# Norm tiles evacuated by VectorE, ready-scaled, with the sum of squares behind ScalarE and the queue order around them shifted: a two-block transformer kernel on one core

## The chip, the cores and the metric

One core of a Trainium2 chip. The metric is the device time of one launch in microseconds (us), the median of several runs. The profile is one execution of the program; its engines are PE (TensorE), DVE (VectorE), ACT (ScalarE), POOL (GpSimd) and SP (the queue that issues most transfers).

## The reference

Input `x` is 512 tokens by 1024 features, float32. The first block:

```
h    = rms_norm(x, norm_g);  proj = h @ w_in
dq, dk, dv, dz, nq, nkv, nz, ng = split(proj)
dq, dk   = rms_norm per 64-wide head (gains diff_q_norm_g, diff_k_norm_g)
nq       = rms_norm per head (nsa_q_norm_g);  k_slc, k_win, kc likewise (nsa_k_norm_g)
o_diff   = differential attention(dq, dk, dv) with ALiBi, gated by silu(dz)
o_nsa    = gated sum of compressed, selected and windowed attention (nq, kc, k_slc, k_win), gated by silu(nz)
x        = x + concat(o_diff, o_nsa) @ w_out
```

The second block (short convolution, top-k sparse attention, gates, feed-forward, final norm) is not touched. A per-head RMS norm divides by `sqrt(mean(q*q) + eps)`. In the kernel `q` is `r*u`, with `u` the raw product `(g*x) @ w` in PSUM and `r = 1/sqrt(mean(x*x)+eps)` of the token (`rbc` holds `r`, the same in all 128 rows).

## The kernel before, in words

The kernel is written engine by engine, each engine with its own in-order instruction queue, and semaphores between them. A planner (the first part of `build`) makes one list, `plan`, of entries such as `matmuls`, `evacuate`, `sums`, `roots`, `finish`; each engine walks that list and issues what concerns it. `later(n, do)` puts an entry n ticks further on, and there is one tick after every piece of projection (4 of the 8 k-tiles of one 128-row tile: 12 matmuls, since each float32 product is made of three fp32r products: high*high, high*low, low*high). So the plan fixes the order inside each queue; it fixes no time.

Weights come in units of 256 columns. Per unit, ACT writes the high part `w_hi` (L1121), POOL the low part `w_lo` (L1030), PE multiplies (L1913). The program begins with idle matmuls on zeros (L2130), then `head()` (L2157): the first two units at once, `dq` tiles 0 and 1 in banks 0 and 1 and two `cmp` tiles in banks 2 and 3, with k outermost, k = 0 to 7. In the last k, PE also sums the squares of x over the features (L2144, L2146), ACT takes the root (L1110, L1111) and DVE the reciprocals (L1429, L1431).

The tiles of kind `dq`, `dk`, `nq`, `kd` are the norm tiles (four, four, four and two, in pairs). For each:

- ACT squares the bank into a scratch row of `L` (L1151 to L1154; with the halves crossed where the index is odd);
- DVE adds `eps_rows` (eps times the token's mean square, L1450) and then evacuates bank times gain into the destination (L1453);
- `sums`: PE sums the squares of a pair over each head with a block matrix of ones (L1954);
- `roots`: ACT takes four half-tile roots (L1196, L1197);
- `finish`: DVE takes one reciprocal per tile (L1517), POOL multiplies the tile by it (L1040).

A bank is free for its next tile once the tile is evacuated (`ve_evac`); the first tile of the third unit, `dk` 0, takes bank 0 and so waits for `dq` 0. The plan of the start of the kernel before is:

```
head, high pieces 0-3 of unit 2, evacuate dq0, dq1, cmp0, cmp1,
matmuls dk0 (k 0-3), small_arrays, matmuls dk0 (k 4-7), evacuate dk0, sums(dq0,dq1),
matmuls dk1 (k 0-3), roots(dq0,dq1), matmuls dk1 (k 4-7), evacuate dk1, finish(dq0), finish(dq1),
hidden 0 (two halves), sums(dk0,dk1), matmuls dq2 (k 0-3), roots(dk0,dk1), turn_hidden 0, ...
```

The same pattern repeats for dq2/dq3 and dk2/dk3 with `hidden` 1 behind them, then for nq0/nq1, nq2/nq3 and kd0/kd1. `hidden` (L2077) is the first matmul of the compression network; DVE copies its rows (L1781) and `turn_hidden` (L2088) transposes them. `cmp_scores` (L2122) are the scores of compressed attention; DVE evaluates them in `compressed` (L1662 to L1668). Attention itself starts at 165.8 us with L1972. The DVE evacuation of a `cmp` tile is six instructions (L1484, L1485, L1493).

The set-up of small arrays (gains times ALiBi steps, halved biases, lambda's dot products, the causal distances) sits at the end of DVE's `head()` (L1417 to L1426), ahead of the reciprocals.

Of the kernel before, what the change touches and what calls it, by code (L numbers as in the profile page):

```python
# [55 lines left out]
def shape_constants():  # L56

    p = np.arange(P)[:, None]
    x = np.arange(T)[None, :]
    dist = (T - P) + p - x  # L60
    mask = np.where(dist < 0, BIG, 0.0)
    ones = np.kron(np.eye(2), np.ones((DH, DH)) / DH)
    c = np.arange(32)[None, None, :]
    t = np.arange(P)[:, None, None] + P * np.arange(NT)[None, :, None]
    ok = (c * CMP_STRIDE + CMP_BLOCK - 1 <= t) & (c < NCMP)
    steps = [np.where(p < DH, 2.0 ** (2 * g + 1), 2.0 ** (2 * g + 2)) for g in range(NSA_HEADS // 2)]
    steps += [np.full((P, 1), 4.0 ** (h + 1)) for h in range(DIFF_HEADS)]
    const = np.concatenate([np.eye(P), ones, mask, np.where(ok, 0.0, BIG).reshape(P, -1),
                            np.where(ok, 1.0, 0.0).reshape(P, -1)] + steps, 1).astype(np.float32)
# [43 lines left out]
def build(nc, a, out):  # L113
# [129 lines left out]
    def evacuated(t):  # L243

        if t.kind in NORM:
            ax_slot(t)
            t.x_in = upto("aux_in")
            t.eps = upto("eps_added")
            t.ve = upto("ve_evac")
            left[t.bank] = [("ve_evac", t.ve)]  # L250
# [57 lines left out]
    def follow(u):  # L308
# [4 lines left out]
        if group[0].kind in NORM:  # L313
            later(2, lambda: sums(group))
        else:
            later(1, lambda: [aux(t) for t in group])
        if group[0].kind == "kd":
            later(4, lambda: finish(group[0]))
            later(6, lambda: finish(group[1]))
            return  # L320
        later(4 if group[0].kind in NORM else 3, lambda: [finish(t) for t in group])

# [187 lines left out]
    for u in head_units:  # L510
        u.used = ("tile_done", u.tiles[-1].done)
    left[4] = left[5] = [("r_root", 2), ("setup_done", 2)]
    emit("head")
    emit("split", u=order[2], of=order[1])
    for o in range(0, PIECE * len(head_part), PIECE):
        emit("high_piece", u=order[2], o=o)
    emit("high_piece", u=order[2], o=PIECE * len(head_part))
    for t in head_tiles:
        evacuated(t)
# [197 lines left out]
    with ctx:  # L717
# [51 lines left out]
        z_tanh = region(15104, 2, T)  # L769
        eps_rows = L[:, 6, :]  # L770
        x_t = zs[:, :, :].rearrange("p a b -> p (a b)").rearrange("p (k n) -> p k n", n=T)
# [57 lines left out]
        ST_SS2, ST_BASE, ST_LAST = 224, 228, 232  # L829
        ST_CMN, ST_CSM, ST_TOP, ST_DSS, ST_C2, ST_DC, ST_GNQ, ST_GDQ = 100, 116, 132, 160, 256, 288, 216, 220  # L830
        eps = st[:, ST_EPS:ST_EPS + 1]
# [36 lines left out]
        sq_done, sq_added, ss_mm, r_root, r_done = sem("sq_done"), sem("sq_added"), sem("ss_mm"), sem("r_root"), sem("r_done")  # L868
        z_done, ones_done, eps_added = sem("z_done"), sem("ones_done"), sem("eps_added")
        small_in, w1_in = sem("small_in"), [sem(f"w1_in{j}") for j in range(4)]  # L870
# [51 lines left out]
                       norm_done=norm_done, cmp_lg_done=cmp_lg_done, h_lo_done=h_lo_done,  # L922
                       h_hi_done=h_hi_done, r_root=r_root, setup_done=setup_done,
                       rows_done=rows_done, mix_done=mix_done, gsilu=gsilu, act_done=act_done, part_done=part_done,
# [24 lines left out]
        def normed_at(nth, i):  # L949

            return (NT + 2) * (nth - 1) + i + 1

        gains = dict(dq=lambda idx: st[:, ST_GDQ + idx:ST_GDQ + idx + 1], dk=lambda idx: col[:, R_GDK:R_GDK + 1],
                     nq=lambda idx: st[:, ST_GNQ + idx:ST_GNQ + idx + 1], kd=lambda idx: col[:, R_GKS + idx:R_GKS + idx + 1])
        dests = dict(dq=dq, dk=dk, nq=nq, kd=kda)
# [134 lines left out]
        def _(sc):  # L1090
# [44 lines left out]
            def evacuate(t):  # L1135
# [11 lines left out]
                if kind in NORM:  # L1147
                    sc.wait_ge(tile_done, t.done)
                    wait_free(sc, t.ax_waits)
                    if idx % 2:  # L1150
                        act_fn(scratch(t)[0:DH, :], src[DH:P, :], ACT.Square)  # L1151
                        act_fn(scratch(t)[DH:P, :], src[0:DH, :], ACT.Square).then_inc(aux_in, 1)
                    else:
                        act_fn(scratch(t), src, ACT.Square).then_inc(aux_in, 1)  # L1154
                    return
# [36 lines left out]
            def roots_of(pair, banks):  # L1192

                sc.wait_ge(aux_done, pair[0].aux)
                for n, t in enumerate(pair):
                    act_fn(scratch(t)[0:DH, :], bank[banks[n]][0:DH, :], ACT.Sqrt)  # L1196
                    act_fn(scratch(t)[DH:P, :], bank[banks[1 - n]][DH:P, :], ACT.Sqrt).then_inc(aux_root, 1)  # L1197

# [184 lines left out]
        def _(ve):  # L1383
# [16 lines left out]
            def head():  # L1400

                for q in range(ND // 2):
# [4 lines left out]
                    for k in (2 * q, 2 * q + 1):  # L1407
# [21 lines left out]
                v.reciprocal(rbc[:, :], rbc[:, :]).then_inc(r_done, 1)  # L1429
                ve.wait_ge(r_root, 2)  # L1430
                chain(v.reciprocal(st[:, ST_RR:ST_RR + NT], st[:, ST_RS:ST_RS + NT]))  # L1431
                v.tensor_scalar(st[:, ST_SS:ST_SS + NT], st[:, ST_RR:ST_RR + NT], 0.5, None, ALU.mult).then_inc(r_done, 1)
                ve.wait_ge(r_done, 2)
                ve.wait_ge(setup_done, 2)

            def small_arrays():
                ve.wait_ge(lam_exp, 1)
# [423 lines left out]
        def _(pe):  # L1861
# [266 lines left out]
            pe.wait_ge(zero_done, 1)  # L2128
            for n in range(14):
                mm(bank[4][:, 0:P], idle_rows, idle_rows, start=True, stop=True)  # L2130

            def head():

                for k in range(ND):
                    q = k // 2
                    products = [(n, p) for n in range(4) for p in range(3)]
                    if k < 2:
                        products = [(n, p) for p in range(3) for n in range(4)]
                    for n, p in products:
                        t, j = head_tiles[n], n // 2  # L2140
                        if k == ND - 1 and (n, p) == (2, 0):
                            pe.wait_ge(ones_done, 1)
                            pe.wait_ge(sq_added, ND - 1)
                            mm(bank[4][:, :], ones_all, square_sum, start=True, stop=True)  # L2144
                            for i in range(NT):
                                ins = mm(bank[5][:, 2 * i:2 * i + 2], square_sum[:, P * i:P * i + P], ones_all[:, 0:2],  # L2146
                                         start=True, stop=True)
                            ins.then_inc(ss_mm, 1)
                        if n == 0 and p < 2:
# [155 lines left out]
```

## Time and profile before

| what | value |
|---|---|
| median of 3 runs | 1078.48 us (1078.42 to 1081.04) |
| the profiled execution's own time | 1081.04 us |
| its span, first to last instruction | 1079.1 us |
| PE busy | 1054.3 us (98%) |
| DVE, ACT, POOL busy | 520.7, 456.6, 402.3 us |
| PE busy from 0 to 31 us | 29.35 us |
| PE busy from 31 to 37 us | 0.45 us |
| PE busy from 37 to 166 us | 121.16 us |
| PE busy from 166 us to the end | 903.34 us of 913.10 |

The table's last four lines cut the span where the work around the change lies: the head, one gap, the projections with norm tiles, and everything from the first attention on. A busy PE time includes matmuls at a reduced clock. The profiled execution is the slowest of the three runs; 1.94 us lie outside its span.

### The profile page before, as it was taken

To read this page: it belongs to the slowest core of one execution; us is meant where nothing else is said; L and a number is where in the kernel's file an instruction comes from. 1 tells how busy PE (TensorE), PEld (TensorE's weight loads), DVE (VectorE), ACT (ScalarE), POOL (GpSimd) and SP (SyncE) were. 2 spreads that over 40 slices of the span, in tenths; PEclk is the share of its full clock that TensorE was granted. 3 is DMA by queue.
4 is the path that set the end of the run, shared out by engine and by line. 5 is a ranking of instruction groups with operands and counts; after the bars stand their busy time and mean duration, and the time that the engine had idled before them with its cause. 6 is when DMAs were issued, how large, how long until landed. Compare 5 with 4: busy or idle time off the path is not lost.

```text
span 1079.1 us, 14451 instructions
## 1 busy us (share of the span) xinstructions
PE 1054.3 (98%) x5533; PEld 841.4 (78%) x5533; DVE 520.7 (48%) x1066; ACT 456.6 (42%) x800; POOL 402.3 (37%) x301
## 2 busy tenths in 40 slices
PE   9799999999999999999999999999999999999997
PEld 8567788767678877788877888888888888888886
DVE  6776488787582513898688246140000000032444
ACT  5554447677673424332366433351222122232533
POOL 4463440000104353445200145435453535365772
PEclk9899989999999999999999999999999999999999
DMA  8732122111104233132321222322323232422221
GB/s 271 242 117 78 43 65 94 40 40 40 40 2 156 70 98 98 53 104 78 118 72 47 72 85 78 117 77 81 116 79 116 78 117 78 136 79 98 78 98 78
DMA packets 85337, 97.80 MB, mean 91 GB/s; under 512 B 7800, under 2 KB 70520, under 8 KB 85280
## 3 DMA queue, kind: packets, MB, share of 16 engines
q1 hardware_dynamic: 84336, 94.58, 27.8%
q0 software_dynamic: 560, 2.12, 0.6%
q8 instruction: 37, 0.61, 0.2%
q10 hardware_dynamic: 384, 0.33, 0.1%
q14 instruction: 20, 0.16, 0.0%
HBM read 94.90 MB, written 2.12 MB: 90 GB/s over the span
## 4 chain that ended last, share of the span: by engine, by line
PE 89%; DVE 6%; issue 2%; ACT 2%; POOL 1%; DVEq 0%; ACTq 0%; POOLq 0%
PE bank L1913 51%; PE bank L2254 22%; PE bank L1972 4%; PE bank L2003 3%; PE bank L2044 3%; DVE L L1517 2%; PE bank L2157 2%; PE bank L2229 1%; PE bank L2020 1%; PE bank L2122 1%; POOL w_lo L1030 1%; PE bank L2130 1%; DVE L L1563 0%; PE bank L1865 0%; DVE L L1450 0%
## 5 line engine op out<-in xcount | busy, mean ns | idle before, releaser
L1030 POOL TENSOR_TENSOR w_lo<-raw,w_hi 128x512 fp32r<-128x512 f32 (+1 forms) x182 | 257.3, 1444 | 408.5 <-ACT w_hi L1121 408.5
L1913 PE MATMUL bank<-h_hi,w_hi 128*128 128x512 f32 (+1 forms) x528 | 213.8, 405 | 6.2 <-DVE pool L1453 6.2
L1913 PE MATMUL bank<-h_hi,w_lo 128*128 128x512 f32 (+1 forms) x528 | 207.9, 394 | 0.0
L1913 PE MATMUL bank<-h_lo,w_hi 128*128 128x512 f32 (+1 forms) x528 | 206.7, 393 | 0.0
L1081 POOL TENSOR_TENSOR w_lo<-raw,w_hi 128x512 fp32r<-128x512 f32 x88 | 110.8, 1291 | 133.5 <-ACT w_hi L1365 67.1
L1121 ACT ACTIVATE w_hi<-raw 128x512 fp32r<-128x512 f32 (+3 forms) x96 | 109.6, 1175 | 109.9 <-PE bank L1913 109.1
L1913 PE MATMUL bank<-w_hi,h_hi 128*128 128x512 f32 (+2 forms) x397 | 146.2, 368 | 0.0
L1913 PE MATMUL bank<-w_hi,h_lo 128*128 128x512 f32 (+2 forms) x397 | 145.1, 366 | 0.0
L1913 PE MATMUL bank<-w_lo,h_hi 128*128 128x512 f32 (+2 forms) x397 | 145.0, 365 | 0.0
L2254 PE MATMUL bank<-h_hi,w_hi 128*128 128x512 f32 x352 | 137.1, 390 | 0.0
L2254 PE MATMUL bank<-h_hi,w_lo 128*128 128x512 f32 x352 | 137.0, 389 | 0.0
L2254 PE MATMUL bank<-h_lo,w_hi 128*128 128x512 f32 x352 | 136.8, 389 | 0.0
L1913 PEld LDWEIGHTS bank<-h_hi,w_hi 128*128 128x128 f32 (+1 forms) x528 | 99.8, 189 | 37.9 <-issue 8.2
L1850 DVE TENSOR_TENSOR pool<-bank,L 128x512 f32 (+1 forms) x22 | 15.2, 692 | 215.7 <-PE bank L2254 215.7
L1913 PEld LDWEIGHTS bank<-h_hi,w_lo 128*128 128x128 f32 (+1 forms) x528 | 99.6, 189 | 22.1
L1913 PEld LDWEIGHTS bank<-h_lo,w_hi 128*128 128x128 f32 (+1 forms) x528 | 99.9, 189 | 19.9 <-DVE h_lo L1812 0.2
L1913 PEld LDWEIGHTS bank<-w_hi,h_hi 128*128 128x128 f32 x397 | 75.4, 190 | 14.3 <-issue 2.1
L1913 PEld LDWEIGHTS bank<-w_hi,h_lo 128*128 128x128 f32 x397 | 75.4, 190 | 11.8
L1913 PEld LDWEIGHTS bank<-w_lo,h_hi 128*128 128x128 f32 x397 | 75.3, 190 | 11.9
L2254 PEld LDWEIGHTS bank<-h_hi,w_hi 128*128 128x128 f32 x352 | 66.1, 188 | 14.2 <-ACT h_hi L1327 0.2
L2254 PEld LDWEIGHTS bank<-h_hi,w_lo 128*128 128x128 f32 x352 | 66.1, 188 | 13.7
L2254 PEld LDWEIGHTS bank<-h_lo,w_hi 128*128 128x128 f32 x352 | 66.1, 188 | 13.5
(227 smaller groups left out, 1332.7 us busy)
## 6 DMA issues: line engine op xcount, KB each, us to landing
raw<-in_w_in SPq DMA_DIRECT2D x28, 1024.0 KB, 5.3
raw<-in_w_ffn_gate SPq DMA_DIRECT2D x11, 1024.0 KB, 5.3
raw<-in_w_ffn_up SPq DMA_DIRECT2D x11, 1024.0 KB, 5.3
raw<-in_w_out SPq DMA_DIRECT2D x8, 1024.0 KB, 5.1
raw<-in_w_ffn_down SPq DMA_DIRECT2D x8, 1024.0 KB, 5.1
pool<-in_cmp_w SPq DMA_DIRECT2D x4, 1024.0 KB, 8.2
raw<-in_w_in SPq DMA_DIRECT2D x6, 512.0 KB, 4.0
raw<-in_w_ffn_down SPq DMA_DIRECT2D x4, 768.0 KB, 4.3
```

The source lines that it names most:

```text
L1030: nc.gpsimd.tensor_tensor(w_lo[:, u.n % 2, cols], raw[:, u.n % 2, cols], w_hi[:, u.n % 2, cols].bitcast(F32), ALU.subtract).then_inc(lo_do ...
L1081: nc.gpsimd.tensor_tensor(w_lo[:, n % 2, cols], raw[:, n % 2, cols], w_hi[:, n % 2, cols].bitcast(F32), ALU.subtract).then_inc(lo_done, 1)
L1121: act_fn(w_hi[:, u.n % 2, cols], raw[:, u.n % 2, cols], ACT.Copy).then_inc(hi_done, 1)
L1517: v.reciprocal(r, r).then_inc(recip_done, 1)
L1850: v.tensor_tensor(x, bank[2 + j][:, :], L[:, j, :], ALU.mult).then_inc(act_done, 1)
L1913: ins = mm(bank[t.bank][0:t.m, 0:u.width if u.token else T], stationary, moving, start=first and n == 0, stop=last and n == len(products) ...
L1972: ins = mm(bank[S_BANKS[c]][:, columns(job, p)], q, k, start=True, stop=True)
L2003: ins = nc.tensor.transpose(dst[:, o:o + P], L[:, (job.r + c) % LRING, o:o + P], ident)
L2020: ins = mm(O[:, P * p:P * p + P], turned(job.t)[:, o:o + P], dv[:, j, P * g:P * g + P], start=j == 0, stop=j == i)
L2044: ins = mm(O[DH * half:DH * half + DH, P * i:P * i + P], x, turned(job.t + half)[:, o:o + P], start=dsa and j == 0, stop=j == i and (dsa o ...
L2157: ins = mm(bank[t.bank][:, :], slot(w, j, head_units[j])[:, k, t.c0:t.c0 + P], x[:, k, :], start=k == 0 and p == 0, stop=k == ND - 1 and p ...
L2254: ins = mm(bank[2 * j + m][:, :], w[:, k, P * m:P * m + P], x[:, k, :], start=n == 0, stop=n == len(products) - 1)
```

## The change

Four edits, made together.

1. **Norm tiles.** DVE now takes the tile first, straight from PSUM, and multiplies it by `rbc` as it evacuates it (with the ALiBi step too for `dq` and `nq`). ACT then squares the evacuated tile in SBUF (two half instructions for odd tiles and for all `nq`, one otherwise) and, for `dk` and `kd` alone, multiplies the tile by its gain with one more instruction (`ACT.Copy`, behind a wait for its own squares). The gains of queries are folded into those of keys. The added `eps_rows` are gone; the roots take `eps` as a bias. PE's `sums` wait for ACT (`aux_in`) and no longer for DVE (`eps_added`).
2. **Set-up.** DVE's set-up of small arrays moves from `head()` into `small_arrays`, behind the evacuations of the four head tiles. ACT waits for it (`setup_done`) at the first norm tile, `dq` 0.
3. **Order.** `sums` come 1 tick after their unit, where they came 2 behind it; `finish` 3 ticks after, where it was 4 (for `kd` 3 and 5, where it was 4 and 6). `dq` 0 and 1 are evacuated ahead of the last high piece of unit 2 in the plan.
4. **Head.** The sum of squares of x on PE stands ahead of k = 6, where it stood within k = 7. There are 18 idle matmuls, where there were 14.

```diff
         if t.kind in NORM:
             ax_slot(t)
+            t.ve = upto("ve_evac")
             t.x_in = upto("aux_in")
-            t.eps = upto("eps_added")
-            t.ve = upto("ve_evac")
+            t.squared = upto("row_squares") if t.kind in ("dk", "kd") else None
...
         if group[0].kind in NORM:
-            later(2, lambda: sums(group))
+            later(1, lambda: sums(group))
...
         if group[0].kind == "kd":
-            later(4, lambda: finish(group[0]))
-            later(6, lambda: finish(group[1]))
+            later(3, lambda: finish(group[0]))
+            later(5, lambda: finish(group[1]))
             return
-        later(4 if group[0].kind in NORM else 3, lambda: [finish(t) for t in group])
+        later(3, lambda: [finish(t) for t in group])
...
+    for t in head_tiles[:2]:
+        evacuated(t)
     emit("high_piece", u=order[2], o=PIECE * len(head_part))
-    for t in head_tiles:
+    for t in head_tiles[2:]:
         evacuated(t)
...
                 if kind in NORM:
-                    sc.wait_ge(tile_done, t.done)
+                    if t.x_in == 1:
+                        sc.wait_ge(setup_done, 1)
+                    sc.wait_ge(ve_evac, t.ve)
                     wait_free(sc, t.ax_waits)
-                    if idx % 2:
-                        act_fn(scratch(t)[0:DH, :], src[DH:P, :], ACT.Square)
-                        act_fn(scratch(t)[DH:P, :], src[0:DH, :], ACT.Square).then_inc(aux_in, 1)
-                    else:
-                        act_fn(scratch(t), src, ACT.Square).then_inc(aux_in, 1)
+                    x = dests[kind][:, idx, :]
+                    for half in range(2):
+                        from_, rows = slice(DH * half, DH * half + DH), slice(DH * (half ^ idx % 2), DH * (half ^ idx % 2) + DH)
+                        scale = 1.0 / step_value(kind, idx, half) if kind in ("dq", "nq") else 1.0
+                        if idx % 2 or kind == "nq":
+                            ins = act_fn(scratch(t)[rows, :], x[from_, :], ACT.Square, scale=scale)
+                        elif half == 0:
+                            ins = act_fn(scratch(t), x, ACT.Square, scale=scale)
+                    if t.squared:
+                        ins.then_inc(row_squares, 1)
+                        sc.wait_ge(row_squares, t.squared)
+                        ins = act_fn(x, x, ACT.Copy, scale=gains[kind](idx))
+                    ins.then_inc(aux_in, 1)
                     return
...
                 if kind in NORM:
-                    ve.wait_ge(aux_in, t.x_in)
-                    v.tensor_tensor(scratch(t), scratch(t), eps_rows, ALU.add).then_inc(eps_added, 1)
+                    ve.wait_ge(tile_done, t.done)
                     if kind in ("nq", "kd") and idx == 0:
                         ve.wait_ge(hid_mm, 2)
-                    v.tensor_scalar(dests[kind][:, idx, :], src[:, :], gains[kind](idx), None, ALU.mult).then_inc(ve_evac, 1)
+                    if kind in ("dq", "nq"):
+                        v.scalar_tensor_tensor(dests[kind][:, idx, :], src[:, :], steps_at(kind, idx), rbc[:, :],
+                                               ALU.mult, ALU.mult).then_inc(ve_evac, 1)
+                    else:
+                        v.tensor_tensor(dests[kind][:, idx, :], src[:, :], rbc[:, :], ALU.mult).then_inc(ve_evac, 1)
...
             def small_arrays():
+                ve.wait_ge(cols_in, 16)
                 ve.wait_ge(small_in, 16 * N_SMALL)
+                v.tensor_scalar(col[:, R_GDK:R_GDK + 1], col[:, R_GDK:R_GDK + 1], col[:, R_GDQ:R_GDQ + 1], None, ALU.mult)
+                v.tensor_scalar(col[:, R_GKC:R_GKC + 3], col[:, R_GKC:R_GKC + 3], col[:, R_GNQ:R_GNQ + 1], None, ALU.mult)
...
                 v.tensor_tensor(causal_distance, causal_distance, mask, ALU.add).then_inc(setup_done, 1)
-                ve.wait_ge(r_root, 1)
-                v.tensor_scalar(eps_rows, bank[4][:, :], EPS / D, EPS * EPS, ALU.mult, ALU.add).then_inc(setup_done, 1)
...
             def sums(pair, banks, waits):
-                pe.wait_ge(eps_added, pair[1].eps)
+                pe.wait_ge(aux_in, pair[1].x_in)
...
-            for n in range(14):
+            for n in range(18):
                 mm(bank[4][:, 0:P], idle_rows, idle_rows, start=True, stop=True)
...
                 for k in range(ND):
+                    if k == ND - 2:
+                        pe.wait_ge(ones_done, 1)
+                        pe.wait_ge(sq_added, ND - 1)
+                        mm(bank[4][:, :], ones_all, square_sum, start=True, stop=True)
```

## Rows read from the trace of the kernel before

**Rows 1.** The page: the span, and the busy time of each engine.

```profile
span 1079.1 us, 14451 instructions
PE 1054.3 (98%) x5533; PEld 841.4 (78%) x5533; DVE 520.7 (48%) x1066; ACT 456.6 (42%) x800; POOL 402.3 (37%) x301
```

**Rows 2.** Waits of PE over the span: us in total, times, longest.

```profile
PE bank L2088 <- DVE pool L1781: 4.0, 2, 2.0
PE bank L2122 <- DVE pool L1668: 2.4, 1, 2.4
...
PE bank L2122 <- POOL pool L1040: 1.5, 1, 1.5
```

**Rows 3.** Timeline of PE: start us, us, engine, line, what.

```profile
1.01 5.46 PE L2130 MATMUL bank<-vc 128*128 128x128 f32 x28 [1.01 <-POOL vc L1051]
...
7.35 1.09 PE L2157 MATMUL bank<-h_lo,w_hi 128*128 128x512 f32 x4
...
22.97 0.39 PE L2157 MATMUL bank<-h_hi,w_hi 128*128 128x512 f32 x1
...
27.05 1.02 PE L2144 MATMUL bank<-pool 128*128 128x512 f32 x2
...
28.72 0.48 PE L2157 MATMUL bank<-h_hi,w_hi 128*128 128x512 f32 x1
...
36.55 0.79 PE L1913 MATMUL bank<-h_hi,w_hi 128*128 128x512 f32 x1 [6.19 <-DVE pool L1453]
...
51.70 3.71 PE L2077 MATMUL bank<-pool,zs 128*62 128x128 f32 x64
```

**Rows 4.** Timeline of DVE, 23 to 61 us.

```profile
23.67 0.69 DVE L1413 TENSOR_TENSOR pool<-pool 128x512 f32<-128x512 f32 x1
...
24.97 0.69 DVE L1426 TENSOR_TENSOR pool<-pool,const 128x512 f32<-128x512 f32 x1
...
30.22 3.34 DVE L1429 RECIPROCAL rbc<-rbc 128x512 f32<-128x512 f32 x1
...
34.12 1.72 DVE L1450 TENSOR_TENSOR L<-L 128x512 f32<-128x512 f32 x1
35.76 0.74 DVE L1453 TENSOR_SCALAR pool<-bank,st 128x512 f32<-128x512 f32 x1
...
38.09 0.67 DVE L1484 TENSOR_TENSOR zs<-bank,rbc 64x512 f32<-64x512 f32 x1
...
47.56 0.15 DVE L1438 TENSOR_TENSOR st<-st 128x1 f32<-128x1 f32 x1
...
54.30 6.55 DVE L1517 RECIPROCAL L<-L 128x512 f32<-128x512 f32 x2
```

**Rows 5.** Timeline of ACT, 28 to 48 us.

```profile
28.90 0.69 ACT L1110 ACTIVATE rbc<-bank,st 128x512 f32<-128x512 f32 x1 [6.59 <-PE bank L2146]
...
45.10 0.60 ACT L1154 ACTIVATE L<-bank 128x512 f32<-128x512 f32 x1 [8.13 <-PE bank L1913]
45.72 1.28 ACT L1196 ACT_TABLE_LOAD   x1
47.01 0.59 ACT L1196 ACTIVATE L<-bank 64x512 f32<-64x512 f32 x1
```

**Rows 6.** The chain that ended last, in order of time: start us, us, what.

```profile
46.09 5.70 PE bank L1913 x24
...
126.69 2.23 PE bank L2122 x32
...
149.10 16.75 PE bank L1913 x120
```

**Rows 7.** Four stretches at a low clock: length, PE, PEld, DVE, ACT, POOL busy, PEclk, DMA.

```profile
32.40:39.50 7.10, 2.95 (x7) 2.37 (x8) 7.00 (x10) 4.50 (x5) 6.85 (x6) 0.52 0.62 180
...
145.30:152.10 6.80, 6.62 (x46) 6.59 (x47) 2.88 (x2) 5.00 (x8) 1.55 (x2) 0.50 0.60 154
sum 19.70, PE 15.37 PEld 13.20 DVE 9.88 ACT 9.50 POOL 14.05; mean PE 3.84 PEld 3.30 DVE 2.47 ACT 2.38 POOL 3.51
```

More of the change, by code:

```diff
@@ L67, in shape_constants @@
     steps += [np.full((P, 1), 4.0 ** (h + 1)) for h in range(DIFF_HEADS)]
+    steps = [-(DH ** -0.5) * x for x in steps]
     const = np.concatenate([np.eye(P), ones, mask, np.where(ok, 0.0, BIG).reshape(P, -1),
@@ L511, in build @@
         u.used = ("tile_done", u.tiles[-1].done)
-    left[4] = left[5] = [("r_root", 2), ("setup_done", 2)]
+    left[4] = left[5] = [("r_root", 2)]
     emit("head")
@@ L769, in build @@
         z_tanh = region(15104, 2, T)
-        eps_rows = L[:, 6, :]
         x_t = zs[:, :, :].rearrange("p a b -> p (a b)").rearrange("p (k n) -> p k n", n=T)
@@ L829, in build @@
         ST_SS2, ST_BASE, ST_LAST = 224, 228, 232
-        ST_CMN, ST_CSM, ST_TOP, ST_DSS, ST_C2, ST_DC, ST_GNQ, ST_GDQ = 100, 116, 132, 160, 256, 288, 216, 220
+        ST_CMN, ST_CSM, ST_TOP, ST_DSS, ST_C2, ST_DC = 100, 116, 132, 160, 256, 288
         eps = st[:, ST_EPS:ST_EPS + 1]
@@ L868, in build @@
         sq_done, sq_added, ss_mm, r_root, r_done = sem("sq_done"), sem("sq_added"), sem("ss_mm"), sem("r_root"), sem("r_done")
-        z_done, ones_done, eps_added = sem("z_done"), sem("ones_done"), sem("eps_added")
+        z_done, ones_done, row_squares = sem("z_done"), sem("ones_done"), sem("row_squares")
         small_in, w1_in = sem("small_in"), [sem(f"w1_in{j}") for j in range(4)]
@@ L922, in build @@
                        norm_done=norm_done, cmp_lg_done=cmp_lg_done, h_lo_done=h_lo_done,
-                       h_hi_done=h_hi_done, r_root=r_root, setup_done=setup_done,
+                       h_hi_done=h_hi_done, r_root=r_root,
                        rows_done=rows_done, mix_done=mix_done, gsilu=gsilu, act_done=act_done, part_done=part_done,
@@ L951, in normed_at, with steps_at, step_value @@
             return (NT + 2) * (nth - 1) + i + 1
-        gains = dict(dq=lambda idx: st[:, ST_GDQ + idx:ST_GDQ + idx + 1], dk=lambda idx: col[:, R_GDK:R_GDK + 1],
-                     nq=lambda idx: st[:, ST_GNQ + idx:ST_GNQ + idx + 1], kd=lambda idx: col[:, R_GKS + idx:R_GKS + idx + 1])
+        gains = dict(dk=lambda idx: col[:, R_GDK:R_GDK + 1], kd=lambda idx: col[:, R_GKS + idx:R_GKS + idx + 1])
+        def steps_at(kind, idx):
+            o = K_STEP + idx + (NSA_HEADS // 2 if kind == "dq" else 0)
+            return const[:, o:o + 1]
+        def step_value(kind, idx, half):
+            return -(DH ** -0.5) * (2.0 ** (2 * idx + 1 + half) if kind == "nq" else 4.0 ** (idx + 1))
         dests = dict(dq=dq, dk=dk, nq=nq, kd=kda)
@@ L1195, in roots_of @@
                 for n, t in enumerate(pair):
-                    act_fn(scratch(t)[0:DH, :], bank[banks[n]][0:DH, :], ACT.Sqrt)
-                    act_fn(scratch(t)[DH:P, :], bank[banks[1 - n]][DH:P, :], ACT.Sqrt).then_inc(aux_root, 1)
+                    act_fn(scratch(t)[0:DH, :], bank[banks[n]][0:DH, :], ACT.Sqrt, bias=eps[0:DH, :])
+                    act_fn(scratch(t)[DH:P, :], bank[banks[1 - n]][DH:P, :], ACT.Sqrt, bias=eps[DH:P, :]).then_inc(aux_root, 1)
             def scaled(i):
@@ L1414, in head, with small_arrays @@
                                         ALU.add).then_inc(sq_added, 1)
+                ve.wait_ge(r_root, 1)
+                v.reciprocal(rbc[:, :], rbc[:, :]).then_inc(r_done, 1)
+                ve.wait_ge(r_root, 2)
+                chain(v.reciprocal(st[:, ST_RR:ST_RR + NT], st[:, ST_RS:ST_RS + NT]))
+                v.tensor_scalar(st[:, ST_SS:ST_SS + NT], st[:, ST_RR:ST_RR + NT], 0.5, None, ALU.mult).then_inc(r_done, 1)
+                ve.wait_ge(r_done, 2)
                 ve.wait_ge(const_in, 16)
+            def small_arrays():
+                ve.wait_ge(cols_in, 16)
                 ve.wait_ge(small_in, 16 * N_SMALL)
-                for r, base in ((R_GNQ, 0), (R_GDQ, 4)):
-                    v.tensor_scalar(st[:, ST_GNQ + base:ST_GNQ + base + 4], const[:, K_STEP + base:K_STEP + base + 4],
-                                    col[:, r:r + 1], -(DH ** -0.5), ALU.mult, ALU.mult)
+                v.tensor_scalar(col[:, R_GDK:R_GDK + 1], col[:, R_GDK:R_GDK + 1], col[:, R_GDQ:R_GDQ + 1], None, ALU.mult)
+                v.tensor_scalar(col[:, R_GKC:R_GKC + 3], col[:, R_GKC:R_GKC + 3], col[:, R_GNQ:R_GNQ + 1], None, ALU.mult)
                 v.tensor_scalar(col[:, R_BGATE:R_BGATE + 16], col[:, R_BGATE:R_BGATE + 16], 0.5, None, ALU.mult)
@@ L1426, in head @@
                 v.tensor_tensor(causal_distance, causal_distance, mask, ALU.add).then_inc(setup_done, 1)
-                ve.wait_ge(r_root, 1)
-                v.tensor_scalar(eps_rows, bank[4][:, :], EPS / D, EPS * EPS, ALU.mult, ALU.add).then_inc(setup_done, 1)
[L1429 to L1436, printed above, removed]
                 ve.wait_ge(lam_exp, 1)
@@ L2134, in head @@
                 for k in range(ND):
+                    if k == ND - 2:
+                        pe.wait_ge(ones_done, 1)
+                        pe.wait_ge(sq_added, ND - 1)
+                        mm(bank[4][:, :], ones_all, square_sum, start=True, stop=True)
+                        for i in range(NT):
+                            ins = mm(bank[5][:, 2 * i:2 * i + 2], square_sum[:, P * i:P * i + P], ones_all[:, 0:2],
+                                     start=True, stop=True)
+                        ins.then_inc(ss_mm, 1)
                     q = k // 2
@@ L2140, in head @@
                         t, j = head_tiles[n], n // 2
[L2141 to L2148, printed above, removed]
                         if n == 0 and p < 2:
```

## The prediction

> **What bounds the kernel.** I read the page first: PE is busy 1054.3 of 1079.1 us [rows 1], so no other engine can matter except by making PE wait. Then PE's list of waits. Besides the first wait of 6.19 us at 36.55 us [rows 3] it has 4.0 us in two waits of `turn_hidden` for DVE's copies, and 2.4 and 1.5 us ahead of `cmp_scores` [rows 2]: together 14.1 us, all ahead of the first attention at 165.8 us. Then the timelines of PE, DVE and ACT up to there, to see why each of these ends when it does, and last the stretches of low clock. The reader should see that the first wait is DVE's chain: root of the token norm at 28.90 [rows 5], its reciprocal of 3.34 us from 30.22, small ones, the 1.72 us addition at 34.12 and the evacuation at 35.76 [rows 4]. The `turn_hidden` waits stand behind two reciprocals of 6.55 us together, in DVE's queue from 54.30 us [rows 4].
>
> So the change is worth what it does to PE's waits before 166 us. The additions that DVE is spared are worth nothing by themselves.
>
> **Head: what the change does to the first wait.** The 28 instructions of 14 idle matmuls start at 1.01 and the next work is in place by 6.22: 0.186 us each [rows 3]. Eight more bring the end to about 7.7 us. Before, the second group of four head products starts at 7.35 [rows 3]; after, the first four take 0.9 us from 7.7, so that group starts at 8.6. The head is 1.3 us late. k = 6, at 22.97 before [rows 3], is reached at 24.3. The last addition of squares ends at 24.36 [rows 4], so the sum of squares, now ahead of k = 6, waits 0.1 us or nothing. It takes 28.72 - 27.05 = 1.7 us [rows 3] and ends at 26.1. ACT's root takes 0.7 [rows 5], the reciprocal 3.3, the small operations between it and 34.12 about 0.6 [rows 4]: DVE can evacuate `dq` 0 at 30.8 and is done at 31.5. PE has k = 6 and 7 behind the sum, 24 matmuls at 0.227 us (18 of them take 27.05 - 22.97 = 4.08 us [rows 3]), and ends at 31.5. So the wait of 6.19 us is gone, and `dk` 0 starts at 31.5.
>
> **Where the wait goes.** After 12 matmuls of `dk` 0 (half of the 5.70 us that 24 take [rows 6]) PE is at 34.3 us. The next entry of its queue is now `sums(dq0, dq1)`, one tick after the head, and it waits for ACT's squares of `dq` 1. ACT stands at `dq` 0 and waits for `setup_done`. DVE sets that only in `small_arrays`, which the plan puts behind the evacuations of all four head tiles. DVE's queue: `dq` 0 and 1 until 32.2 (0.7 us each, as 35.76 [rows 4]), then two `cmp` tiles, 47.56 - 38.09 = 9.5 us [rows 4], until 41.7, then the set-up. Before, that lay from 24.3 to 25.7 [rows 4], in DVE's idle time ahead of the root; now nothing covers it: 1.4 us, until 43.1. ACT's squares of `dq` 0 and 1 are three instructions of 0.6 us [rows 5], until 44.9. PE stands from 34.3 to 44.9: **10.6 us**. Queued behind ACT's wait is the last high piece of unit 2, so POOL's low piece and the second half of `dk` 0; it is ready at about 46.8, and PE needs it later than that, since `sums` and the small matmuls take 2 us first and the piece serves only k = 6 and 7.
>
> **The pairs behind.** For every later pair two things change at once. `sums` wait for DVE's evacuation and then ACT's squares, in place of ACT's squares and DVE's addition. And `finish` of the pair before now stands, in DVE's queue, ahead of the evacuation of the second tile. Take dq0/dq1 and `dk` 1. Counted from the last product of `dk` 0: DVE's evacuation 0.7, ACT's square and gain 1.25, a table load 1.28, the roots of `dq` 0 two times 0.61 [rows 5], then both reciprocals, 6.55 [rows 4], then DVE's evacuation of `dk` 1, 0.7, then ACT's two squares and gain, 1.85. With 0.3 for handovers that is 13.85 us. PE on its side has `dk` 1, 5.65 [rows 6], and the first half of `hidden`, 1.82 of 3.65 us [rows 3], 7.5 in sum, and then wants the sums: **6.3 us** of waiting. The same sum for the others:
>
> - dk2/dk3: no table load (ACT still has that of the roots): 12.5 against 7.5, **5.0 us**.
> - nq2/nq3: two squares and no gain on either side, and a table load, since `hidden` took another table: 13.1 against `nq` 3 and 12 more matmuls, 8.5: **4.6 us**.
> - kd0/kd1: 12.5 against `kd` 1, 5.65, `cmp_scores`, 2.2, and a `dv` tile of 24 matmuls, 3.3 (a fifth of the 16.75 us of 120) [rows 6], 11.1: **1.4 us**.
> - dq2/dq3, nq0/nq1: the reciprocals before them are done when the second tile ends, no wait.
>
> The roots cannot come sooner: they stand behind the evacuation of the next unit's first tile on ACT. The page "ScalarE: Activation LUTs" of the Trainium skill (section "What ACT_TABLE_LOAD costs") gives a switch of set about 2.66 us, load and drain. The row has the root at 47.01, right behind a load of 1.28 at 45.72 [rows 5]. By the page the two terms with a load would each be 1.4 us larger, and the time 2.8 us more; the sum keeps the row.
>
> **What is won behind the head.** `sums` now stands between the halves of `hidden`, so DVE's copy of the hidden rows is no longer behind reciprocals (the next ones stand behind the copy): both `turn_hidden` waits go, 4.0 us. The POOL product and the logits ahead of `cmp_scores` are done before PE, which has itself become late: 2.4 and 1.5 us go too. The small copies and the transfers stay covered: the units' loads follow POOL's low parts, all of which keep 3 us or more.
>
> **Clock.** After its waits PE works at a granted clock of 0.5, its lower level of 1.2 GHz: four stretches with 15.37 us of PE work in them [rows 7], so 7.7 us lost. After the first gap 2.95 us of work were slow [rows 7], 1.5 us lost. Four long waits at that price and the fifth at 0 to 3.4 us (half of the 6.8 from 145.3 [rows 7]) lose 6.0 to 9.4. Net -1.7 to +1.7; I take 0.
>
> **Sum.** New waits 10.6 + 6.3 + 5.0 + 4.6 + 1.4 = 27.9. Old ones -14.1. Longer warm-up and the rests at k = 6 and `dk` 0: 1.4 (bounds 0.6 and 1.7). Clock 0. Together +15.2 us. PE's own instructions are otherwise the same. The profiled execution has 1081.0 us; it would become 1096.2. It is the slowest of three, 2.6 above the median, so the median would go from 1078.5 to 1093.7: **1094 us**. Two bounds on the unseen: evacuating with `rbc` costs 0.67 to 0.74 us (the rows of L1484 and L1453 [rows 4]), or up to 1.72 like the addition that ran beside POOL at 34.12 [rows 4]; it stands twice in each of four chains, so +0 to +8, and I take the near row, since L1484 also reads a bank and `rbc` and POOL worked beside it. ACT's squares and the gain now read SBUF; the rows have 0.60 from a bank [rows 5], and a shorter or longer one, by up to 0.1, would move the sum of four chains by 1.6 either way.
>
> **Rivals.**
>
> - *Faster, no pair waits.* If the roots and two reciprocals of a pair fit ahead of the second tile's end, only the removals stay: and with no wait for the set-up either the change would win 14.1 and up to 7.7 and pay 1.4: 1058 to 1066. It decides where the chain from the first tile to the second reciprocal's end, 11.0 us, is below the 5.65 of one tile. For it: DVE is 48% busy. Against: 6.55 of the 11.0 are two instructions whose rows are seen.
> - *The set-up is not waited for.* If the set-up were done before ACT comes to `dq` 0, `sums` would start at 34.3. PE would have `dk` 0 done near 39.4, but DVE, with the `cmp` tiles, the set-up and the small copies, is not free for it before 44 to 45: 5.2 of the 10.6 come back in the next wait, and one slow clock of 1.5 is saved, 6.9 in all: 1087. For it: only that the set-up itself is short. Against: its place in the queue.
> - *The clock stays low after each wait*, as from 145.3 to 152.1: five times 3.4 in place of the 7.7, +9.3: 1103.
> - *The reads of `rbc` collide with POOL*, half of the +8: 1098.
> - *The chain is as short as the shortest reading* (roots overlap the second tile; each pair's wait 1.5 less): 1088.
>
> **How the numbers follow.** My forecast (1090 to 1098, which takes in the table load's other price) 0.68; the set-up rival 0.07; shorter chains 0.08; collisions beyond 1098 and the low clock 0.09; faster 0.05; gains and losses that cancel within 0.3% (3.2 us, about what a measurement of this kernel can tell from no change) 0.03. The range 1086 to 1100 leaves out under 2 in 10. Slower by over 0.3%: 0.92; within: 0.03; faster: 0.05.
>
> **What would show it.** PE's first matmul of `dk` 0 at 31.5 us without a wait. One wait of 10 to 11 us at L1954's line (now that of `sums`), from about 34 us, for ACT, with the `cmp` evacuations and the set-up under it on DVE. Four more waits of `sums` for ACT, 6.3, 5.0, 4.6 and 1.4 us, with two reciprocals on DVE under each. No wait at `turn_hidden` or `cmp_scores`. The first attention at about 181 us, and the rest of the trace of the same length as before. It would be wrong if the reciprocals start before the next unit's first tile ends, or if the first wait ends before the `cmp` evacuations do.

## The result: 2.3% slower, in the places forecast, by more than forecast

| | median, us | range, us | executions |
|---|---|---|---|
| kernel before, beside it | 1078.81 | 1078.42 to 1081.04 | 4 |
| changed kernel | 1104.96 | 1101.25 to 1105.29 | 4 |

The ratio, taken over all executions, is 1.023, with a 95% interval of 1.0204 to 1.0256. Ratios further down are against executions of the kernel before that ran beside each experiment, 17 or 19 of them, which spread from 1078.0 to 1084.6 us. The direction and the waits were forecast, the clock was mis-sized; 1104.96 lies outside the range of 1086 to 1100, and the size is 26 us where 15 were forecast.

The page of the changed kernel (of before: [rows 1]):

```profile
span 1099.6 us, 14461 instructions
PE 1057.6 (96%) x5541; PEld 841.3 (77%) x5541; DVE 508.4 (46%) x1051; ACT 465.8 (42%) x808; POOL 399.0 (36%) x301
```

DVE has 12 us less to do and the kernel takes 20.5 us more of span. PE's list of waits says where (of before: [rows 2] and the wait of 6.19 us in [rows 3]). L1977 is `sums`, L1936 the projection matmuls, L2161 the sum of squares of x:

```profile
PE bank L1977 <- ACT L L1168: 15.4, 2, 10.2
PE bank L1977 <- ACT pool L1174: 12.1, 2, 6.7
PE bank L1977 <- ACT zs L1174: 2.3, 1, 2.3
...
PE bank L2161 <- DVE pool L1434: 0.9, 1, 0.9
...
PE bank L1936 <- DVE pool L1473: 0.5, 1, 0.5
```

Five waits of `sums`, 10.2, 6.7, 5.4, 5.2 and 2.3 us, 29.8 in all. Neither `turn_hidden` nor `cmp_scores` waits any more. DVE's timeline shows why (of before: [rows 4]):

```profile
30.25 1.11 DVE L1440 TENSOR_SCALAR st<-st 128x4 f32<-128x4 f32 x1
31.40 1.41 DVE L1473 SCALAR_TENSOR_TENSOR pool<-bank,const,rbc 128x512 f32<-128x512 f32 x2
32.72 0.67 DVE L1507 TENSOR_TENSOR zs<-bank,rbc 64x512 f32<-64x512 f32 x1
...
42.73 0.69 DVE L1456 TENSOR_TENSOR pool<-pool,const 128x512 f32<-128x512 f32 x1
...
53.88 0.69 DVE L1476 TENSOR_TENSOR pool<-bank,rbc 128x512 f32<-128x512 f32 x1 [2.36 <-PE bank L1936]
58.72 6.57 DVE L1540 RECIPROCAL L<-L 128x512 f32<-128x512 f32 x2 [4.15 <-ACT L L1218]
65.20 0.63 DVE L1476 TENSOR_TENSOR pool<-bank,rbc 128x512 f32<-128x512 f32 x1
```

The set-up ends at 43.4, behind the `cmp` tiles. The evacuation of `dk` 1, at 65.20, stands right behind the two reciprocals, though PE's last product for that tile starts at 58.91, so that it was ready 5.9 us sooner. ACT's side (of before: [rows 5]):

```profile
43.46 0.63 ACT L1170 ACTIVATE L<-pool 128x512 f32<-128x512 f32 x1 [14.96 <-DVE pool L1456]
...
55.27 0.72 ACT L1174 ACTIVATE pool<-pool,col 128x512 f32<-128x512 f32 x1
56.01 1.28 ACT L1217 ACT_TABLE_LOAD   x1
57.31 0.68 ACT L1217 ACTIVATE L<-bank,st 64x512 f32<-64x512 f32 x1
```

ACT idles 14.96 us, and what ends the idle time is the last instruction of the set-up. And the stretches of low clock, with their length, busy times and granted clock (of before: [rows 7]):

```profile
39.30:52.90 13.60, 7.47 (x21) 3.33 (x22) 6.14 (x17) 5.80 (x7) 6.26 (x6) 0.52 0.33 102
65.90:72.70 6.80, 4.76 (x36) 3.15 (x38) 0.00 (x0) 4.60 (x7) 0.73 (x1) 0.50 0.00 0
103.50:110.30 6.80, 5.27 (x40) 3.58 (x40) 0.00 (x0) 4.58 (x8) 0.22 (x1) 0.50 0.01 2
141.00:147.80 6.80, 4.95 (x15) 2.76 (x16) 0.50 (x1) 3.16 (x3) 4.25 (x4) 0.50 0.00 0
sum 34.00, PE 22.45 PEld 12.82 DVE 6.64 ACT 18.14 POOL 11.46; mean PE 5.61 PEld 3.21 DVE 1.66 ACT 4.53 POOL 2.86
```

Each begins within one of the first four waits and outlasts it. Some 22 us of PE's work lie in them, where it was 15 [rows 7]. From the chain, the first attention now starts here (of before: 149.10 + 16.75 = 165.85 us, [rows 6]):

```profile
170.94 15.41 PE bank L1936 x120
186.35 1.07 PE bank L1995 x8
```

That is 20.5 us later, the whole loss of span. From 200 to 1070 us PE is busy 866.4 us in both kernels.

### The profile page after: what moved, and what is told of

Its sections match the earlier page's. It is cut to its first block, busy times and chain, and to the rows that moved or that the text cites. A ratio compares the mean times of both kernels' runs of the same rounds, so it can differ in the third digit from the quotient of the medians.

```text
span 1099.6 us, 14461 instructions
## 1 busy us (share of the span) xinstructions
PE 1057.6 (96%) x5541; PEld 841.3 (77%) x5541; DVE 508.4 (46%) x1051; ACT 465.8 (42%) x808; POOL 399.0 (36%) x301
## 4 chain that ended last, share of the span: by engine, by line
PE 87%; DVE 7%; ACT 3%; issue 2%; DMA 0%; SPq 0%; DVEq 0%; ACTq 0%
PE bank L1936 51%; PE bank L2277 22%; PE bank L1995 4%; PE bank L2026 3%; PE bank L2067 3%; DVE L L1540 2%; PE bank L1977 1%; PE bank L2252 1%; DVE pool L1434 1%; PE bank L2043 1%; ACT L L1168 1%; PE bank L2100 1%; DVE L L1586 0%; DMA zs<-in_x_t 0%; PE bank L1888 0%
## 5 line engine op out<-in xcount | busy, mean ns | idle before, releaser
L1936 PE MATMUL bank<-h_hi,w_hi 128*128 128x512 f32 (+1 forms) x528 | 213.2, 404 | 0.5 <-DVE pool L1473 0.5
L1936 PE MATMUL bank<-h_hi,w_lo 128*128 128x512 f32 (+1 forms) x528 | 207.1, 392 | 0.0
L1936 PE MATMUL bank<-h_lo,w_hi 128*128 128x512 f32 (+1 forms) x528 | 206.2, 392 | 0.0
L1936 PE MATMUL bank<-w_hi,h_hi 128*128 128x512 f32 (+2 forms) x397 | 145.4, 366 | 0.0
L1936 PE MATMUL bank<-w_hi,h_lo 128*128 128x512 f32 (+2 forms) x397 | 144.5, 364 | 0.0
L1936 PE MATMUL bank<-w_lo,h_hi 128*128 128x512 f32 (+2 forms) x397 | 144.5, 364 | 0.0
L1936 PEld LDWEIGHTS bank<-h_hi,w_hi 128*128 128x128 f32 (+1 forms) x528 | 99.6, 189 | 31.9 <-issue 7.9
L1936 PEld LDWEIGHTS bank<-h_hi,w_lo 128*128 128x128 f32 (+1 forms) x528 | 99.3, 188 | 21.9
L1873 DVE TENSOR_TENSOR pool<-bank,L 128x512 f32 (+1 forms) x22 | 15.2, 692 | 215.7 <-PE bank L2277 215.7
L1936 PEld LDWEIGHTS bank<-h_lo,w_hi 128*128 128x128 f32 (+1 forms) x528 | 99.7, 189 | 19.7 <-DVE h_lo L1835 0.2
L1936 PEld LDWEIGHTS bank<-w_hi,h_hi 128*128 128x128 f32 x397 | 74.8, 188 | 14.5 <-issue 2.1
L1936 PEld LDWEIGHTS bank<-w_lo,h_hi 128*128 128x128 f32 x397 | 74.8, 188 | 11.8
L1936 PEld LDWEIGHTS bank<-w_hi,h_lo 128*128 128x128 f32 x397 | 74.8, 188 | 11.6
```

What stands on the lines that cost most here:

```text
L1873: v.tensor_tensor(x, bank[2 + j][:, :], L[:, j, :], ALU.mult).then_inc(act_done, 1)
L1936: ins = mm(bank[t.bank][0:t.m, 0:u.width if u.token else T], stationary, moving, start=first and n == 0, stop=last and n == len(products) ...
```

## The experiments

Two theories stood at the start. Mine: the loss comes from where instructions stand in the queues, namely the wait for the set-up on ACT and `finish` ahead of the second tile's evacuation on DVE, and what the waits do not explain comes from the clock. The rival: the new chain itself (DVE evacuates, then ACT squares and applies the gain) is too long for PE, wherever the rest stands.

**e1: `finish` back at 4 ticks.**

```diff
-            later(3, lambda: finish(group[0]))
-            later(5, lambda: finish(group[1]))
+            later(4, lambda: finish(group[0]))
+            later(6, lambda: finish(group[1]))
...
-        later(3, lambda: [finish(t) for t in group])
+        later(4 if group[0].kind in NORM else 3, lambda: [finish(t) for t in group])
```

> The changed kernel with `finish` put back to 4 ticks (kd: 4 and 6), `sums` left at 1 tick. Theory (the pair waits come from the two reciprocals that stand ahead of the second tile's evacuation in DVE's queue): the waits of `sums` for the four pairs fall from 6.7, 5.4, 5.2 and 2.3 us to 1.0, 1.0, 0 and 0, the wait of 10.2 us for the set-up stays, the first attention starts at about 163 us where it is 186, and the time is 1078 to 1083. Rival (the longer chain evacuate, square, gain is itself what PE waits for, wherever `finish` stands): the four waits keep 4 us or more each and the time stays above 1095.

Measured: 1080.55 us (1079.93 to 1081.15), ratio to the kernel before 1.000 (0.9983 to 1.0017). This one change of order takes back 24 of the 26 us. Of the 21.3 us by which the span is shorter (1078.3 for 1099.6), PE rests 15.9 less and is busy 5.4 less (1052.2 for 1057.6 us) in as many instructions: up to 200 us one stretch of low clock is left, where there were four. PE's waits in it:

```profile
PE bank L1977 <- ACT L L1168: 10.4, 2, 10.2
...
PE bank L1977 <- ACT pool L1174: 1.9, 2, 1.0
```

The pair waits are 1.0, 0.9 and 0.2, and the wait for the set-up keeps its 10.2. DVE now has

```profile
59.90 0.69 DVE L1476 TENSOR_TENSOR pool<-bank,rbc 128x512 f32<-128x512 f32 x1 [4.77 <-PE bank L1936]
60.50 6.55 DVE L1540 RECIPROCAL L<-L 128x512 f32<-128x512 f32 x2
```

the evacuation at 59.90, as soon as PE has the tile, and the reciprocals behind it. The rival needed 4 us or more per pair; it falls.

**e2: `sums` back at 2 ticks, `finish` left at 3.**

```diff
-            later(1, lambda: sums(group))
+            later(2, lambda: sums(group))
```

> The changed kernel with `sums` put back to 2 ticks, `finish` left at 3. Theory: PE has 12 more matmuls (2.8 us) or half of `hidden` (1.8 us) ahead of each wait, so the pair waits become 3.8, 2.5, 1.0 and 0 us. The wait for the set-up does not go, it moves to the second half of `dk` 0, whose last low piece stands behind the same wait on ACT (11 us). First attention at about 172 us, time 1088 to 1093. Rival (the first wait is caused by the place of `sums` and not by the wait for `setup_done`): the first wait goes, time below 1083.

Measured: 1085.10 us (1084.86 to 1085.77), ratio 1.0039 (1.0022 to 1.0056). That is 3 us below what I had expected; the rival wanted less than 1083.

```profile
PE bank L1936 <- POOL w_lo L1041: 9.5, 1, 9.5
PE bank L1977 <- ACT pool L1174: 7.1, 2, 4.8
...
PE bank L1977 <- ACT L L1168: 1.2, 1, 1.2
```

The wait for the set-up moved, as forecast, to the low piece of `dk` 0 whose high piece stands behind it on ACT, and is 9.5. The pair waits are 4.8, 2.3 and 1.2. So the place of `sums` hides part of the late evacuation; the place of `finish` is what makes it late.

**e3: ACT waits for the set-up at `dk` 0 and not at `dq` 0.**

```diff
-                    if t.x_in == 1:
+                    if t.kind == "dk" and idx == 0:
                         sc.wait_ge(setup_done, 1)
```

> The changed kernel with ACT's wait for `setup_done` moved from `dq` 0 to `dk` 0, the first tile whose gain needs it; all else left. Theory: PE's wait of 10.2 us in sums(dq0,dq1) goes, but about half comes back in sums(dk0,dk1), 11.8 us in place of 6.7, because DVE is busy with the `cmp` evacuations, set-up and copies until about 45 us; the later waits stay. First attention about 7 us earlier, time 1094 to 1098. Rival (the wait is fully added to the end): 1091 or less.

Measured: 1095.21 us (1094.06 to 1097.42), ratio 1.0138 (1.0101 to 1.0175), 10 us below the changed kernel and within what was expected. PE's waits:

```profile
PE bank L1977 <- ACT pool L1174: 17.3, 2, 12.0
PE bank L1977 <- ACT L L1168: 5.1, 1, 5.1
```

The 10.2 are gone, and the next wait is 12.0 in place of 6.7: half of it came back one pair later, since DVE is still at its `cmp` tiles.

**e4 and e5: idle matmuls in the five waits.** They go into the bank that `sums` is about to write. No wait is removed; only PE's clock is kept up. The edit is shown with the counts of e5:

```diff
-                pe.wait_ge(aux_in, pair[1].x_in)
                 wait_free(pe, waits)
                 if pair[0].aux == 1:
                     pe.wait_ge(const_in, 16)
+                for _ in range(dict(dq=(45, 0), dk=(29, 23), nq=(0, 22), kd=(9,))[pair[0].kind][pair[0].idx // 2]):
+                    mm(bank[banks[0]][:, 0:P], ident, ident, start=True, stop=True)
+                pe.wait_ge(aux_in, pair[1].x_in)
```

> The changed kernel with idle matmuls on the identity, into the bank that `sums` is about to use, in the five waits (85, 55, 44, 42 and 18 of them, about 0.114 us each, somewhat less than the waits last). The result of the kernel is unchanged. It keeps PE's clock up and removes no wait. Theory (the clock after the waits is the missing part of the sum): the granted clock is 0.99 or more, the waits stay as long together with the filling, the time is 1089 to 1092, and all executions agree within 0.5 us. Rival (the clock costs no more after than before): 1099 or more.

e4, with 85, 55, 44, 42 and 18 of them, came out at 1116.05 us (1115.90 to 1116.43). I had mis-sized the filling: in its chain it takes 18.98, 12.48, 10.02, 9.38 and 4.02 us, 54.9 for 29.8 us of waits, 25.1 too long. With the counts right:

> As the filling before, with 45, 29, 23, 22 and 9 idle matmuls: one took 0.223 us there, not 0.114, so that the filling ran 25 us over the waits. Now it ends just before each wait does (10.0, 6.5, 5.1, 4.9 and 2.0 us for waits of 10.2, 6.7, 5.4, 5.2 and 2.3). Theory (the clock is the part of the loss that the waits do not explain): no stretch of low clock, span 1099.6 less the 11 us lost to it, about 1089, time 1090 to 1092, and executions within 0.5 us of each other. Rival (the clock takes no part): 1101 or more.

Measured: 1092.10 us (1092.04 to 1092.17), ratio 1.0111 (1.0088 to 1.0134). The first stretch, which had a clock of 0.54 from 38 to 53 us, in e5:

```profile
38.00:53.00 15.00, 14.75 (x101) 11.96 (x100) 8.33 (x20) 6.34 (x8) 6.10 (x5) 1.00 0.30 92
```

The clock is worth 9.2 us in the profiled executions (1101.38 against 1092.17) and 12.9 between the medians, and the four executions of e5 lie within 0.13 us of each other, where those of the changed kernel spread over 4.0. The page "TensorE: Matmul & The Clock Gate" of the Trainium skill (section "Terms") puts the penalty at about the throttled time multiplied by one minus the ratio of the clocks. Counted on the 22.45 us of work in the low stretches that is an estimate of 11.2, and the traces agree to 2 us; counted on the whole 34.00 us, part of which PE only waits, it would be 17.0, and they do not agree.

**e6: the kernel before with the ticks of the changed one** (1 tick for `sums`, 3 for `finish`, 3 and 5 for kd).

> The kernel before with only the order changed: `sums` at 1 tick, `finish` at 3 (kd: 3 and 5); its own evacuation, set-up and head. Theory: here too DVE's addition for the second tile stands behind two reciprocals, but the chain to them is shorter (no evacuation ahead of ACT's square, no gain): waits of `sums` of 4, 2, 2 and 0 us, both `turn_hidden` waits gone, and the head's wait of 6.2 us as before. Time 1078 to 1083. Rival (the order alone costs what it costs in the changed kernel, with 20 us of pair waits): 1090 or more.

Measured: 1080.26 us (1079.01 to 1080.80), ratio 0.9998 (0.9986 to 1.0011). Its waits:

```profile
PE bank L1954 <- DVE L L1450: 8.0, 3, 3.2
PE bank L1913 <- DVE pool L1453: 6.2, 1, 6.2
```

The same order costs 8.0 us of pair waits there, not 19.6, and the removed waits pay for them. So neither edit 3 nor edit 1 costs the 20 us alone: with ACT squaring the bank by itself, the roots and reciprocals have no evacuation and no gain ahead of them. In e6 the reciprocals start 3.4 us behind ACT's square of `dk` 0 (50.38 and 46.98 us), in the changed kernel 4.8 behind DVE's evacuation of it (58.72 and 53.88). The combination costs.

**e7 and e8: the set-up back in `head()`.** It stands ahead of the reciprocals, where DVE idles for ACT's root; `finish` is back at 4 ticks (e7), and `sums` at 2 as well (e8).

```diff
                         v.tensor_tensor(square_sum, ...).then_inc(sq_added, 1)
+                ve.wait_ge(cols_in, 16)
+                ve.wait_ge(small_in, 16 * N_SMALL)
+                ve.wait_ge(const_in, 16)
+                v.tensor_scalar(col[:, R_GDK:R_GDK + 1], col[:, R_GDK:R_GDK + 1], col[:, R_GDQ:R_GDQ + 1], None, ALU.mult)
...
+                v.tensor_tensor(causal_distance, causal_distance, mask, ALU.add).then_inc(setup_done, 1)
                 ve.wait_ge(r_root, 1)
```

> The changed kernel with the set-up back in `head()`, ahead of the reciprocals, in DVE's idle time, and `finish` back at 4 ticks (kd 4 and 6). Theory: both mechanisms that cost are gone. No wait of 10 us; one of about 4 us is left in sums(dk0,dk1) (DVE's `cmp` evacuations hold back dk0 until 43 us); first attention 10 us before that of the kernel before, at about 156 us; time 1067 to 1072. Rival (the chain through DVE and ACT costs about what the norm in the evacuation saves): 1077 or more.

> The one before with `sums` also back at 2 ticks: the changed kernel without edits 2 (set-up) and 3 (ticks). Theory: sums(dk0,dk1) waits 2.4 us in place of 4.3; `turn_hidden` waits about 0.3 us each, since the copies stand ahead of the reciprocals; first attention at about 154 us; time 1065 to 1070, 1 to 3 us below e7. Rival (sums at 2 ticks puts the `turn_hidden` waits of 2.0 us each back, as in the kernel before): above e7.

Measured: e7 1073.29 us (1072.36 to 1073.69), ratio 0.9936 (0.9919 to 0.9953); e8 1070.31 us (1069.62 to 1071.06), ratio 0.9911 (0.9893 to 0.9928). Both are faster than the kernel before, but e7 lies 1.3 us above its range and e8 0.3 above. The one large wait of e7 is 5.9 us, where 4 were expected; in e8 it is 3.9, where 2.4 were expected:

```profile
PE bank L1977 <- ACT pool L1174: 3.9, 1, 3.9
```

The waits of 2.0 us at `turn_hidden` do not come back, so the rival of e8 falls too, but not for the reason in the expectation. The copies stand behind the reciprocals, as in the kernel before. For the second `hidden`, which starts at 82.99 us before and at 80.95 in e8, DVE's rows are, first before and then in e8:

```profile
84.93 0.74 DVE L1453 TENSOR_SCALAR pool<-bank,col 128x512 f32<-128x512 f32 x1
85.60 6.55 DVE L1517 RECIPROCAL L<-L 128x512 f32<-128x512 f32 x2
92.07 0.53 DVE L1781 COPY pool<-bank 62x128 f32<-62x128 f32 x2
...
81.06 0.69 DVE L1476 TENSOR_TENSOR pool<-bank,rbc 128x512 f32<-128x512 f32 x1 [6.01 <-PE bank L1936]
81.67 6.55 DVE L1540 RECIPROCAL L<-L 128x512 f32<-128x512 f32 x2
88.14 0.53 DVE L1804 COPY pool<-bank 62x128 f32<-62x128 f32 x2
```

Before, the evacuation comes 1.94 us behind the start of `hidden`, since ACT's two squares and DVE's addition (0.69 us at 84.33) stand ahead of it. In e8, and in e10, it comes 0.11 us behind, and the reciprocals and the copies move up with it.

**e9 and e10: the halves of e8.** e9 is the kernel before with edit 4 alone (18 idle matmuls, sum of squares ahead of k = 6). e10 is e8 without edit 4.

> The kernel before with edit 4 alone: 18 idle matmuls, and the sum of squares ahead of k = 6. Theory: the sum ends 2.8 us sooner (26.1 in place of 28.9), the head about 0.5 us later, so that the wait of 6.2 us at `dk` 0 becomes 2.5 to 3 us; time 1074 to 1077. Rival (the earlier sum only moves the wait into the head): 1078 or more.

> e8 without edit 4: the norm taken in the evacuation (edit 1) on the set-up, ticks and head of the kernel before. Theory: the wait at `dk` 0 is about 4 us (no addition ahead of the evacuation), the `turn_hidden` and `cmp_scores` waits are gone, sums(dk0,dk1) waits 1 to 2 us; time 1073 to 1076. Rival (edit 1 gives nothing without edit 4): 1078 or more.

Measured: e9 1078.65 us (1073.89 to 1080.53), ratio 0.9962 (0.9944 to 0.998); e10 1070.78 us (1070.60 to 1071.34), ratio 0.9904 (0.9881 to 0.9926). In e9 the wait at `dk` 0 falls from 6.2 to 2.2 us, but its median lies above my range, in that of the rival, and its executions spread over 6.6 us. The rival's mechanism does not show: PE's wait for the sum of squares in the head is 0.2 us. In e10 the wait at `dk` 0 is there, and the next is shorter:

```profile
PE bank L1936 <- DVE pool L1473: 4.6, 1, 4.6
...
PE bank L1977 <- ACT pool L1174: 2.5, 1, 2.5
```

4.6 + 2.5 = 7.1 us, where e8 has 0.5 + 3.9 = 4.4. Its time is within 0.5 us of e8's, and it lies 2 us below my range. Edit 1, with the old set-up, ticks and head, is nearly the whole gain; edit 4 adds nothing that can be told apart once edit 1 is there. The other half of edit 3, `dq` 0 and 1 evacuated ahead of the last high piece, is in e8 and e10 alike, and no run takes it out. More than half of the gain is clock: of the 10.1 us of span that e10 saves (1069.0 for 1079.1), PE is busy 6.1 less (1048.2 for 1054.3 us) and rests 4.0 less. One stretch of low clock is left in it, with 3.2 us of PE's work, where there were four with 15.4.

**e11: e8 with 17 idle matmuls in its wait of 3.9 us.**

> e8 with 17 idle matmuls (3.8 us) in its one wait of sums(dk0,dk1), 3.9 us. Theory (each wait of some 4 us costs 1.7 us more through the clock): no stretch of low clock up to 200 us, time 1068 to 1069.5, and executions closer together than the 1.4 us of e8. Rival: unchanged or longer than e8, 1070 or more.

Measured: 1070.18 us (1069.81 to 1072.02), ratio 0.9903 (0.9879 to 0.9926). That is above the 1068 to 1069.5 expected, in the rival's range, and 0.1 us from e8: nothing gained. The granted clock stays up, but the filling has to wait 2.0 us for its bank first (ACT's roots of the pair before) and then runs over the end of the wait by about as much as the clock gives.

## Why the prediction was wrong, point by point

- **The first wait at `dk` 0 goes.** Right: 0.5 us are left. `dk` 0 starts at 32.2, forecast 31.5. The four more idle matmuls cost 0.5 us of PE's time (5.93 for 5.46) and not 1.3, for the later ones run fast (the next work starts at 6.69); PE therefore reaches k = 6 early and waits there, 0.9 us. The 0.5 at `dk` 0 stand under a small DVE operation, at 30.25, that takes 1.11 us where it took 0.45 before; why is not shown. Sum: 1.9 where 1.4 stood.
- **It comes back in `sums`, as a wait for the set-up.** Right: 10.2 for 10.6 us, at 35 us, with the `cmp` tiles and the set-up under it. e3 and e7 confirm it by taking it away.
- **Four pair waits from two reciprocals ahead of the evacuation.** Right in place and cause (e1), each forecast too small: 6.7, 5.4, 5.2, 2.3 for 6.3, 5.0, 4.6, 1.4. Roots with a bias operand take 0.68 us, not 0.59; the gain takes 0.72 and the squares from SBUF 0.63, where I had 0.60. Together with the first, 29.8 for 27.9: +1.9. The evacuations that read `rbc` take 0.63 to 0.76 us, so nothing of the 8 us allowed for collisions came.
- **The table load.** The load at 56.01 is 1.28 us and the root starts at 57.31, so the row was the right price. By the 2.66 us of the page "ScalarE: Activation LUTs" of the Trainium skill (section "What ACT_TABLE_LOAD costs") it would have started 1.4 us later; the trace does not agree.
- **The old waits go.** Right, all 14.1 us. But that the additions DVE is spared are worth nothing by themselves does not hold: in the kernel before one stood ahead of the evacuation that ends the first wait (1.72 us), and others, with ACT's squares, ahead of the reciprocals under both `turn_hidden` waits. Part of what e8 and e10 win is their going.
- **Clock, "net -1.7 to +1.7; I take 0".** This step failed. I had priced each long wait at the 1.5 us lost behind the first wait of before. The four stretches hold 7.47, 4.76, 5.27 and 4.95 us of PE's work, of which half is lost: 11.2 us, 2.8 a wait, where 6.0 to 9.4 stood in the forecast. Less the 7.7 of before that is +3.5. PE's busy time rose by 1057.6 - 1054.3 = 3.3 us, 0.5 of it the idle matmuls: 2.8 us in the profiled execution, the term taken here. With it the account of that execution closes: 1.9 + 0.5 + 2.8 = 5.2, and 20.3 measured against 15.2 forecast is 5.1.
- **The step to the median.** It failed for the same reason. I carried the sum from the profiled execution to the median by the 2.6 us between them before. Of the changed kernel the profiled execution (1101.38) is one of the two shorter ones; three of the other four, at 1104.8 to 1105.3, have a mean clock of 0.978 where it has 0.983. So 2.6 + 3.6 us more: 1093.7 + 5.1 + 6.2 = 1105.0. e5 shows that both sizes are clock: with the waits filled all executions are at 1092.1, 12.9 us below the median.

Of the forecast rivals the nearest was the one in which the clock stays low after each wait (1103). It had been given less than a tenth. That it came so near is in part luck: it adds 9.3 us for the clock, the profiled execution shows 2.8, and the rest of its distance was made up by the waits (1.9), the head (0.5) and the longer executions (3.6 more). What stays open is why some executions lose 4 us more to the clock than others. The kernel before does the same (1078.0 us at a mean clock of 0.993, 1084.6 at 0.988), so that the spread did not come with the change; no run here tells more than that and that filling the waits ends it.

## What to carry to other kernels

Before moving work into an engine's queue, write down what is ahead of it there: here two reciprocals of 6.5 us ahead of one evacuation, moved by one tick, cost 24 us, and the same edit of the tiles with the old order is the better kernel (e8 and e10, ratios 0.991 and 0.990). Time that is saved on an engine which is half idle is worth nothing only if it is not on the chain to one of PE's waits, and the squares and the addition were. A semaphore wait holds up everything behind it on its engine, so put it at the first instruction that needs the value, and put set-up work in a gap that exists. A sum made of waits should price the clock behind each wait by a range over all the slow stretches that the trace shows (here 1.3 to 3.3 us each in the kernel before, 2.8 on average in the changed one), not by one of them, and the range should take in the spread between executions that comes with it.

## What the runs showed of the hardware that I had not expected

- Behind four waits of 5 to 10 us the granted clock was at 0.5 (1.2 GHz) for 6.8 to 13.6 us in a row, part of it within the wait. With the waits filled it never fell, and the spread between four executions went from 4.0 us to 0.1.
- An ACT square root of 64x512 took 0.68 us with a bias operand from SBUF and 0.59 without; a copy of 128x512 with a scale per partition took 0.72, a square with a constant scale 0.63.
- An idle 128x128 float32 matmul on the identity took 0.223 us at full clock, twice what the 128-column matmuls of `hidden` take each (3.71 us for 64 instructions [rows 3], two to a matmul).
